# One wide TensorE product or two half-wide ones: splitting block-diagonal fp32 products by head

## The chip, the cores and the metric

The kernel runs on one core of a Trainium2 chip. The metric is the device time of one execution in microseconds. Three runs of the kernel before took 1160.96, 1162.03 and 1163.07 us, so the median is 1162.03 us.

## What is computed

One inference step of a single decoder layer for 256 prompt tokens and 8 sequences of 8 sampled tokens (320 token columns in all), in fp32. The part that the change touches is branch A, the RWKV-7 time mixing with 16 heads of 64 channels. Cut to what matters:

```python
z = h @ w_in                                   # [r | k | v | g_rwkv | u_pool | g_pool | gates]
def step(S, inp):                              # per head: S is 64x64, [value, key]
    r_t, w_t, k_t, v_t, a_t, b_t = inp
    sa = jnp.einsum('bhij,bhj->bhi', S, a_t)
    S = S * w_t[..., None, :] + sa[..., :, None] * b_t[..., None, :] + v_t[..., :, None] * k_t[..., None, :]
    o = jnp.einsum('bhij,bhj->bhi', S, r_t)
    return S, o
S, o = lax.scan(step, S0, xs)                  # over the tokens of each sequence
```

Around it stand the projections with 2048-row weights (`w_in`, `w_branch`, `w_out`, `w_ple_gate`), norms and gates.

## The kernel before

**Two kinds of matmul.** The large projections are cut into tiles of 128 output columns. Each tile is 16 k-tiles, and each k-tile is three matmuls of 128 stationary columns and 320 (or 328) moving token columns, in the `fp32r` type: high part by high part, high weight by low input, low weight by high input (`passes`, L1727 to L1729). They form a long dense stream. ScalarE casts the weights to their high part (L709), VectorE subtracts to get the low part (L1085), and the stream waits for both (`lo_ready`).

**Head pairs.** The 1024 RWKV channels are worked as eight pairs of heads, 128 partitions each. The recurrence is computed in chunks of 64 tokens: five chunks per pair (`G` = 5), four of the prompt (`GP` = 4) and one that holds the 8 x 8 sampled tokens. A pair's small matrices are fp32 and block diagonal: `flat(ABD, g)` is a 128 x 128 stationary operand with head 0 in rows and columns 0 to 63, head 1 in 64 to 127, and zeros elsewhere. One product with it serves both heads, and head h's result lands in output partitions 64h to 64h+63. The moving operand has 64 columns, in one case (L1863, the initial states of the sampled sequences) 80, in the scores (L1869, L1874) 128.

**The order on TensorE** is written out by hand in `mix(r, q)`, once per pair, while `Stream(q)` feeds k-tiles of the next pair's six projection tiles in between. `st.advance(n)` issues n k-tiles, that is 3n matmuls of the stream. Per pair: 25 k-tiles, the bonus sum (L1854), 3 k-tiles, eight products with the states (L1863), ten score products (L1869, L1874), 31 k-tiles, eight transposes, then two levels of `products(n)` (L1882, four products each) and `update(n)` (L1889, four each), which invert a triangular matrix, with 3 and 2 k-tiles behind them. Then comes a chain over the four prompt chunks, in each of which the right-hand side (L1915 to L1921), 2 k-tiles, the solution (L1927, L1929), 1 k-tile, and the new state (L1932, L1934) follow each other. At the end stand the outputs of all five chunks (L1945 to L1950), a product of 512 columns for the sampled states (L1958, L1959), and the group norm's sums.

**VectorE** takes part in each step of this chain: it multiplies the scores by masks (L1317, L1326), works the small inverses (L1324 to L1400), masks and adds the products (L1423, L1433), and in the chain copies the right-hand side (L1439) and the solution (L1444, L1448) out and scales the state (L1458, L1461). The queue of VectorE is written by hand as well; the low parts of the weights (`go(j)`, L1085) stand at fixed places between these steps. ScalarE spreads results into block-diagonal form (L847 to L900).

**Waits.** TensorE signals a group through its last matmul (`last.then_inc`), and waits before a group for the operands that VectorE or ScalarE makes.

Of the kernel before, what the change touches and what calls it, by code (L numbers as in the profile page):

```python
# [30 lines left out]
P = 128  # L31
# [7 lines left out]
TB = 8  # L39
T = TP + NB * TB  # L40
TS = T + NB
C = 64
BLK = 32
G = T // C
# [126 lines left out]
def build(nc, x_prompt, x_sample, state_wkv, state_shift, state_pool, p_prompt, p_sample, norm_pre, norm_post,  # L171
# [3 lines left out]
    with ExitStack() as ctx:  # L175
# [4 lines left out]
        def at(word, name, shape, dt=F32):  # L180
            size = int(np.prod(shape[1:])) * (2 if dt == BF16 else 4)
            used[name] = (word, word + (size + 3) // 4)
            return nc.alloc_sbuf_tensor_at(name, list(shape), dt, offset=base + 4 * word)
# [58 lines left out]
        aBD = r1.take("aBD", [P, G, 2, C])  # L242
# [3 lines left out]
        ABD = r1.take("ABD", [P, G, 2, C])  # L246
        AKBD = r1.take("AKBD", [P, G, 2, C])
        YBD = r1.take("YBD", [P, G, 2, C])
        BtBD = r1.take("BtBD", [P, GP, 2, C])
        KtBD = r1.take("KtBD", [P, GP, 2, C])  # L250
        VtBD = r1.take("VtBD", [P, G, 2, C])
        ZaBD = r1.take("ZaBD", [P, 2, C])
        EndBD = r1.take("EndBD", [P, 2, C])
        S0T = r1.take("S0T", [P, NB, P])
        S0n = r1.take("S0n", [P, NB, C])
        S0D = r1.take("S0D", [P, NB, C])
        UBD, SBD, XBD = bBD, kBD, vBD
# [12 lines left out]
        ar = r1.take("ar", [P, 2, T])  # L270
        Y = r1.take("Y", [P, G, C])
        Tm = r1.take("Tm", [P, G, C])
        ARB = r1.take("ARB", [P, G, C])
        ARK = r1.take("ARK", [P, G, C])
        Vs = r1.take("Vs", [P, G, C])
        Us = r1.take("Us", [P, G, C])
        Am = Us
        Ss = r1.take("Ss", [P, G, C])
        Sd = r1.take("Sd", [P, C])
        RHS = r1.take("RHS", [P, 2, C])  # L280
        Zs = r1.take("Zs", [P, 2, C])
# [6 lines left out]
        zr = at(used["Y"][0], "zr", [P, NB, 2 * TB + C])  # L288
# [101 lines left out]
        x1h = at(used["hh"][0], "x1h", [P, KT * T], F32R)  # L390
        x1l = at(used["hl"][0], "x1l", [P, KT * T], F32R)
        end = max(b for _, b in used.values())
        room = (nc.sbuf_usable_end if not callable(nc.sbuf_usable_end) else nc.sbuf_usable_end())
        assert base + 4 * end <= room, (base + 4 * end, room)
# [5 lines left out]
        B01, B23, B45 = [ctx.enter_context(nc.psum_tensor(f"wide{i}", [P, 1024], F32)) for i in range(3)]  # L400
        B = [w[:, 512 * i:512 * (i + 1)] for w in (B01, B23, B45) for i in range(2)]
# [17 lines left out]
        s = sems  # L419

        def cfs(name):
            a, b = CF[name]
            return cf[:, a:b]
# [5 lines left out]
        ident, istk, ones2, meand = [cfs(n) for n in ("ident", "istk", "ones2", "meand")]  # L429

        def half(q):
            return slice(HD * q, HD * q + HD)
# [5 lines left out]
        def flat(t, g):  # L438

            return t[:, g].rearrange("p h c -> p (h c)")  # L440

        def tok(g):
            return slice(C * g, C * g + C)
# [1277 lines left out]
        def _(pe):  # L1721
            M = nc.tensor
# [21 lines left out]
            def transpose(out, in_):  # L1744
                rows = in_.shape[0]
                return M.transpose(out, in_, ident[0:rows, 0:rows])  # L1746


            pe.wait_ge(s["const_in"], 16)
            for _ in range(WARM):  # L1750
# [3 lines left out]
            for t in range(3):  # L1754
# [8 lines left out]
                for c in range(4):  # L1763
                    if t:
                        pe.wait_ge(s["hT_done"], 4 * (t - 1) + c + 1)
                    for k in range(4):
                        col = P * (4 * c + k)
                        last = M.matmul(B[c][:, P * k:P * k + n], rows_of[:, col:col + P], scales[0:n, t - 1, 0:n],
                                        start=True, stop=True) if t else transpose(B[c][:, P * k:P * k + n], rows_of[:, col:col + P])
# [21 lines left out]
            def key_sum(r, bank, hi, lo):  # L1791
                pe.wait_ge(s["ksq_lo"], r + 1)
                M.matmul(bank[:, 0:T], ones_r[:, :], hi[:, :], start=True, stop=False)
                M.matmul(bank[:, 0:T], ones_r[:, :], lo[:, :], start=False, stop=True).then_inc(s["kk_ps"], 1)
# [21 lines left out]
            for j in range(1, CH_FIRST):  # L1816
# [8 lines left out]
                for n in [2 * k + m for k in MAP_TILES[j] for m in range(2)]:  # L1825
# [3 lines left out]
                             start=k == 0, stop=k == KT - 1).then_inc(s["xw_used"], 1)  # L1829
# [18 lines left out]
            def mix(r, q):  # L1848
# [11 lines left out]
                pe.wait_ge(s["dpl_ready"], r + 1)  # L1860
                pe.wait_ge(s["s0t_ready"], r * 2 + 2)
                for b in range(NB):
                    last = M.matmul(B45[:, P * b:P * b + 2 * TB + C], S0T[:, b, :], zr[:, b, :], start=True, stop=True)  # L1863
                last.then_inc(s["z_ps"], 1)

                pe.wait_ge(s["bbd_ready"], r * 2 + 2)
# [1 line left out]
                for g in range(G):  # L1868
                    last = M.matmul(B01[:, P * g:P * (g + 1)].rearrange("p (a c) -> p a c", a=2), flat(bBD, g),  # L1869
                                    ar[:, :, tok(g)], start=True, stop=True)  # L1870
                last.then_inc(s["score_ps"], 1)
                pe.wait_ge(s["bv_ready"], r + 1)
                for g in range(G):
                    last = M.matmul(B23[:, P * g:P * (g + 1)].rearrange("p (a c) -> p a c", a=2), flat(kBD, g),  # L1874
                                    ar[:, :, tok(g)], start=True, stop=True)
# [3 lines left out]
                def products(n):  # L1879
                    pe.wait_ge(s["y_ready"], r * (LEVELS + 1) + n + 1)  # L1880
                    for g in range(GP):
                        last = M.matmul(B[0][:, tok(g)], flat(ABD, g), Y[:, g, :], start=True, stop=True)  # L1882
                    last.then_inc(s["t_ps"], 1)

                def update(n):
                    pe.wait_ge(s["t_ready"], r * LEVELS + n + 1)
                    pe.wait_ge(s["x_ready"], r * (2 * LEVELS) + 2 * n + 2)
                    for g in range(GP):
                        last = M.matmul(B[1][:, tok(g)], flat(XBD, g), Tm[:, g, :], start=True, stop=True)  # L1889
                    last.then_inc(s["m_ps"], 1)  # L1890

                def turned_keys():
# [17 lines left out]
                for n in range(2):  # L1910
                    last = transpose(B[5][:, P * n:P * (n + 1)], tail4[:, n].rearrange("p h c -> p (h c)"))
                last.then_inc(s["tail_ps"], 1)

                for g in range(GP):
                    M.matmul(B[2][:, 0:C], flat(AKBD, g), Vs[:, g, :], start=True, stop=g == 0)  # L1915
                    if g == 0:
                        M.matmul(B[2][:, C:2 * C], flat(AKBD, G - 1), Vs[:, G - 1, :], start=True, stop=False)
                        last = M.matmul(B[2][:, C:2 * C], ZaBD[:, :, :].rearrange("p h c -> p (h c)"), istk, start=False, stop=True)
                    else:
                        pe.wait_ge(s["s_ready"], r * GP + g)  # L1920
                        last = M.matmul(B[2][:, 0:C], flat(aBD, g), Ss[:, g - 1, :], start=False, stop=True)  # L1921
                    last.then_inc(s["rhs_ps"], 1)
                    st.advance(AFTER["chain_rhs"])
                    if g == 0:
                        pe.wait_ge(s["ybd_ready"], r * 2 + 2)
                    pe.wait_ge(s["rhs_ready"], r * GP + g + 1)
                    last = M.matmul(B[3][:, 0:C], flat(YBD, g), RHS[:, 0, :], start=True, stop=True)  # L1927
                    if g == 0:
                        last = M.matmul(B[3][:, C:2 * C], flat(YBD, G - 1), RHS[:, 1, :], start=True, stop=True)  # L1929
                    last.then_inc(s["u_ps"], 1)  # L1930
                    st.advance(AFTER["chain_u"])
                    M.matmul(B[0][:, 0:C], flat(KtBD, g), Vs[:, g, :], start=True, stop=False)  # L1932
                    pe.wait_ge(s["u_ready"], r * GP + g + 1)
                    M.matmul(B[0][:, 0:C], flat(BtBD, g), Us[:, g, :], start=False, stop=True).then_inc(s["s_ps"], 1)  # L1934
                    if g == 0 and not isinstance(q, int):
                        key_sum(q, B[1], keys_h, keys_l)
                    else:
                        st.advance(AFTER["chain_state"] if g < GP - 1 else AFTER["chain_end"])

                pe.wait_ge(s["ubd_ready"], r * 2 + 2)  # L1940
                for g in range(G):
                    if g == 1:
                        pe.wait_ge(s["sbd_ready"], r * 2 + 2)
                    o = B[4][:, tok(g)]
                    M.matmul(o, flat(VtBD, g), ARK[:, g, :], start=True, stop=False)  # L1945
                    if g == G - 1:
                        M.matmul(o, ident, Zs[:, 1, :], start=False, stop=False)
                    elif g:
                        M.matmul(o, flat(SBD, g - 1), ar[:, 1, tok(g)], start=False, stop=False)
                    last = M.matmul(o, flat(UBD, g), ARB[:, g, :], start=False, stop=True)  # L1950
                last.then_inc(s["o_ps"], 1)

                pe.wait_ge(s["endbd_ready"], r * 2 + 2)
# [29 lines left out]
            with pe.Fori(1, PAIRS) as q:  # L1983
                mix(q - 1, q)
            mix(PAIRS - 1, PAIRS)


# [35 lines left out]
            for k in range(8):  # L2023
                w = NB * BUF
                last = transpose(B[k // 4][:, w * (k % 4):w * (k % 4 + 1)], spt[:, P * k:P * (k + 1)])
# [151 lines left out]
```

## Time and profile before

| | kernel before |
|---|---|
| median of three runs | 1162.03 us |
| span of the profiled execution | 1162.2 us |
| TensorE matmul busy, records | 1143.0 us (98%), 7826 |
| TensorE weight load busy | 1113.6 us (96%) |
| VectorE busy | 815.9 us (70%) |
| ScalarE busy | 524.9 us (45%) |
| chain of waits, share of TensorE | 89% |
| granted TensorE clock, mean | 0.998 |

The profile is of one execution. The head pairs fill the stretch from about 89 to about 600 us; before it stands the loading and turning of the inputs, behind it the second branch, the merge, the output projection and the gate. PE is the matmul side of TensorE and PEld its weight loads, each with its own records. A matmul's recorded time is from its issue to its modelled end, so that records of matmuls overlap; distances between starts say more than means.

### The profile page before, as it was taken

Reading aid. Unit: us, or ns where it says so; the run is one execution under the profiler, and the core shown is the slowest. Engines: PE = TensorE matmul, PEld = TensorE weight load, DVE = VectorE, ACT = ScalarE, POOL = GpSimd, SP = SyncE. Lnnn points to the kernel's source line nnn. Section 1 sums busy time; section 2 is a strip of 40 time slices with the busy share of each in tenths; the row PEclk is TensorE's granted clock in tenths of the full one; section 3 lists DMA queues with packets and bytes.
Section 4 is the critical chain, followed back from the end, with each engine's and each line's share of the span. In section 5 each row is a group of like instructions: output and inputs, shape, how many; then the busy total and the mean of one; then the engine's idle time right before and its main releaser. Section 6 shows DMA issues by size and latency. Waiting matters only on the chain.

```text
span 1162.2 us, 22008 instructions
## 1 busy us (share of the span) xinstructions
PE 1143.0 (98%) x7826; PEld 1113.6 (96%) x7826; DVE 815.9 (70%) x1727; ACT 524.9 (45%) x888; POOL 148.9 (13%) x251
## 2 busy tenths in 40 slices
PE   6999999999999999999999999999999999999998
PEld 6889999999999999999999999999999999989998
DVE  5979898889898898988679644444444487775442
ACT  5444645546474636455363333333333243354332
POOL 2322131204031121211050000000000500000000
PEclk9999999999999999999999999999999999999999
DMA  9714433434334334343464555545555975515551
GB/s 242 189 37 122 119 103 112 109 108 113 108 101 120 100 103 118 103 114 97 118 184 126 157 152 144 147 142 162 144 146 156 259 196 156 148 56 158 161 163 42
DMA packets 279707, 155.08 MB, mean 133 GB/s; under 512 B 7717, under 2 KB 275661, under 8 KB 279012
## 3 DMA queue, kind: packets, MB, share of 16 engines
q1 hardware_dynamic: 272528, 139.65, 43.2%
q0 software_dynamic: 6992, 14.87, 5.1%
q8 instruction: 25, 0.41, 0.2%
q14 instruction: 14, 0.11, 0.0%
q10 hardware_dynamic: 148, 0.04, 0.0%
HBM read 149.15 MB, written 5.61 MB: 133 GB/s over the span
## 4 chain that ended last, share of the span: by engine, by line
PE 89%; DVE 5%; DMA 3%; issue 2%; ACT 1%; SPq 0%; DVEq 0%; ACTq 0%
PE acc L1727 19%; PE acc L1728 18%; PE acc L1729 18%; PE wide L1729 5%; PE wide L1728 5%; PE wide L1727 5%; DVE wl L1085 2%; PE wide L1828 2%; PE wide L2112 1%; PE wide L1746 1%; DMA wraw<-in_w_out 1%; PE wide L1882 1%; PE wide L1863 1%; PE wide L1950 1%; DMA xt<-in_x_prompt 1%
## 5 line engine op out<-in xcount | busy, mean ns | idle before, releaser
L1085 DVE TENSOR_TENSOR wl<-wraw,wh 128x1024 fp32r<-128x1024 f32 x256 | 317.6, 1249 | 167.0 <-ACT wh L709 164.6
L709 ACT CAST wh<-wraw 128x1024 fp32r<-128x1024 f32 x256 | 266.9, 1048 | 217.8 <-PE acc L1729 125.7
L1727 PE MATMUL acc<-hh,wh 128*128 128x320 f32 (+1 forms) x1084 | 348.9, 322 | 2.4 <-DVE hl L1171 1.9
L1728 PE MATMUL acc<-hl,wh 128*128 128x320 f32 (+1 forms) x1084 | 336.5, 310 | 0.0
L1729 PE MATMUL acc<-hh,wl 128*128 128x320 f32 (+1 forms) x1084 | 335.9, 310 | 0.0
L1727 PEld LDWEIGHTS acc<-hh,wh 128*128 128x128 f32 x1084 | 204.4, 189 | 3.7 <-DVE hl L1171 2.4
L1728 PEld LDWEIGHTS acc<-hl,wh 128*128 128x128 f32 x1084 | 204.1, 188 | 0.3
L1729 PEld LDWEIGHTS acc<-hh,wl 128*128 128x128 f32 x1084 | 204.0, 188 | 0.0
L1727 PE MATMUL acc<-x1h,wh 128*128 128x320 f32 x256 | 81.0, 316 | 0.0
L1727 PE MATMUL acc<-mh,wh 128*128 128x320 f32 x256 | 79.4, 310 | 1.5 <-DVE wl L1085 1.5
L1729 PE MATMUL acc<-x1h,wl 128*128 128x320 f32 x256 | 79.1, 309 | 0.0
L1729 PE MATMUL acc<-mh,wl 128*128 128x320 f32 x256 | 79.1, 309 | 0.0
L1728 PE MATMUL acc<-ml,wh 128*128 128x320 f32 x256 | 79.1, 309 | 0.0
L1728 PE MATMUL acc<-x1l,wh 128*128 128x320 f32 x256 | 79.1, 309 | 0.0
L1729 PE MATMUL wide<-hh,wl 128*128 128x320 f32 x192 | 59.5, 310 | 0.0
L1728 PE MATMUL wide<-hl,wh 128*128 128x320 f32 x192 | 59.3, 309 | 0.0
L1727 PE MATMUL wide<-hh,wh 128*128 128x320 f32 x192 | 59.2, 308 | 0.0
L1727 PEld LDWEIGHTS acc<-mh,wh 128*128 128x128 f32 x256 | 48.1, 188 | 1.9 <-DVE wl L1085 1.8
L1728 PEld LDWEIGHTS acc<-x1l,wh 128*128 128x128 f32 x256 | 48.1, 188 | 0.2
L1727 PEld LDWEIGHTS acc<-x1h,wh 128*128 128x128 f32 x256 | 48.1, 188 | 0.2
L1728 PEld LDWEIGHTS acc<-ml,wh 128*128 128x128 f32 x256 | 48.1, 188 | 0.0
L1729 PEld LDWEIGHTS acc<-mh,wl 128*128 128x128 f32 x256 | 48.1, 188 | 0.0
(424 smaller groups left out, 2099.5 us busy)
## 6 DMA issues: line engine op xcount, KB each, us to landing
wraw<-in_w_in SPq DMA_DIRECT2D x160, 512.0 KB, 3.8
wraw<-in_w_branch SPq DMA_DIRECT2D x32, 512.0 KB, 3.9
wraw<-in_w_out SPq DMA_DIRECT2D x32, 512.0 KB, 4.6
wraw<-in_w_ple_gate SPq DMA_DIRECT2D x32, 512.0 KB, 4.1
xt<-in_x_prompt SPq DMA_DIRECT2D x2, 1024.0 KB, 6.8
S0n<-in_state_wkv POOLq DMA_DIRECT2D x64, 32.0 KB, 4.3
out<-so POOLq DMA_DIRECT2D x16, 128.0 KB, 3.6
xt<-in_x_prompt POOLq DMA_DIRECT2D x2, 1024.0 KB, 8.6
```

What stands on the lines that cost most here:

```text
L709: A.copy(wh[:, slot, :], wraw[:, slot, :]).then_inc(s["hi_ready"], 1)
L1085: V.tensor_tensor(wl[:, slot, :], wraw[:, slot, :], wh[:, slot, :].bitcast(F32), ALU.subtract).then_inc(s["lo_ready"], 1)
L1727: M.matmul(out[:, 0:width], wh[:, slot, wcol], hi, start=first, stop=False)
L1728: M.matmul(out[:, 0:width], wh[:, slot, wcol], lo, start=False, stop=False)
L1729: return M.matmul(out[:, 0:width], wl[:, slot, wcol], hi, start=False, stop=last)
L1746: return M.transpose(out, in_, ident[0:rows, 0:rows])
L1828: M.matmul(B[n % 2][0:RANK, 0:T], (lw1, la1)[n % 2][:, k, :], xw[:, n % 4, :], start=k == 0, stop=k == KT - 1).then_inc(s["xw_used"], 1)
L1863: last = M.matmul(B45[:, P * b:P * b + 2 * TB + C], S0T[:, b, :], zr[:, b, :], start=True, stop=True)
L1882: last = M.matmul(B[0][:, tok(g)], flat(ABD, g), Y[:, g, :], start=True, stop=True)
L1950: last = M.matmul(o, flat(UBD, g), ARB[:, g, :], start=False, stop=True)
L2112: last = M.matmul(B[i % 4][:, 0:T], embedding_weights(i)[:, P * k:P * (k + 1)], pT[:, k, :], start=k == 0, stop=k == 1)
```

## The change

A helper `by_head` issues a product twice, for output partitions 0 to 63 and 64 to 127, each time with the 64 stationary columns of that head and with all 128 rows and the same moving operand. It stands in for the single matmul at fifteen places, all in `mix`. Matmuls with 128 or more moving columns, the transposes, the stream and every wait and signal are as before: where a result carried a signal, the second of the two matmuls carries it.

```diff
+            def by_head(out, heads, rhs, start, stop):
+
+                for h in range(2):
+                    last = M.matmul(out[half(h)], heads[:, half(h)], rhs, start=start, stop=stop)
+                return last
...
-                    last = M.matmul(B45[:, P * b:P * b + 2 * TB + C], S0T[:, b, :], zr[:, b, :], start=True, stop=True)
+                    last = by_head(B45[:, P * b:P * b + 2 * TB + C], S0T[:, b, :], zr[:, b, :], True, True)
...
-                        last = M.matmul(B[0][:, tok(g)], flat(ABD, g), Y[:, g, :], start=True, stop=True)
+                        last = by_head(B[0][:, tok(g)], flat(ABD, g), Y[:, g, :], True, True)
...
-                        last = M.matmul(B[1][:, tok(g)], flat(XBD, g), Tm[:, g, :], start=True, stop=True)
+                        last = by_head(B[1][:, tok(g)], flat(XBD, g), Tm[:, g, :], True, True)
...
-                    M.matmul(B[2][:, 0:C], flat(AKBD, g), Vs[:, g, :], start=True, stop=g == 0)
+                    by_head(B[2][:, 0:C], flat(AKBD, g), Vs[:, g, :], True, g == 0)
                     if g == 0:
-                        M.matmul(B[2][:, C:2 * C], flat(AKBD, G - 1), Vs[:, G - 1, :], start=True, stop=False)
-                        last = M.matmul(B[2][:, C:2 * C], ZaBD[:, :, :].rearrange("p h c -> p (h c)"), istk, start=False, stop=True)
+                        by_head(B[2][:, C:2 * C], flat(AKBD, G - 1), Vs[:, G - 1, :], True, False)
+                        last = by_head(B[2][:, C:2 * C], ZaBD[:, :, :].rearrange("p h c -> p (h c)"), istk, False, True)
                     else:
                         pe.wait_ge(s["s_ready"], r * GP + g)
-                        last = M.matmul(B[2][:, 0:C], flat(aBD, g), Ss[:, g - 1, :], start=False, stop=True)
+                        last = by_head(B[2][:, 0:C], flat(aBD, g), Ss[:, g - 1, :], False, True)
...
-                    last = M.matmul(B[3][:, 0:C], flat(YBD, g), RHS[:, 0, :], start=True, stop=True)
+                    last = by_head(B[3][:, 0:C], flat(YBD, g), RHS[:, 0, :], True, True)
                     if g == 0:
-                        last = M.matmul(B[3][:, C:2 * C], flat(YBD, G - 1), RHS[:, 1, :], start=True, stop=True)
+                        last = by_head(B[3][:, C:2 * C], flat(YBD, G - 1), RHS[:, 1, :], True, True)
...
-                    M.matmul(B[0][:, 0:C], flat(KtBD, g), Vs[:, g, :], start=True, stop=False)
+                    by_head(B[0][:, 0:C], flat(KtBD, g), Vs[:, g, :], True, False)
                     pe.wait_ge(s["u_ready"], r * GP + g + 1)
-                    M.matmul(B[0][:, 0:C], flat(BtBD, g), Us[:, g, :], start=False, stop=True).then_inc(s["s_ps"], 1)
+                    by_head(B[0][:, 0:C], flat(BtBD, g), Us[:, g, :], False, True).then_inc(s["s_ps"], 1)
...
-                    M.matmul(o, flat(VtBD, g), ARK[:, g, :], start=True, stop=False)
+                    by_head(o, flat(VtBD, g), ARK[:, g, :], True, False)
                     if g == G - 1:
-                        M.matmul(o, ident, Zs[:, 1, :], start=False, stop=False)
+                        by_head(o, ident, Zs[:, 1, :], False, False)
                     elif g:
-                        M.matmul(o, flat(SBD, g - 1), ar[:, 1, tok(g)], start=False, stop=False)
-                    last = M.matmul(o, flat(UBD, g), ARB[:, g, :], start=False, stop=True)
+                        by_head(o, flat(SBD, g - 1), ar[:, 1, tok(g)], False, False)
+                    last = by_head(o, flat(UBD, g), ARB[:, g, :], False, True)
```

## Rows read from the trace of the kernel before

**Rows 1.** The page, busy us (share of the span) xinstructions, by engine.
```profile
PE 1143.0 (98%) x7826; PEld 1113.6 (96%) x7826; DVE 815.9 (70%) x1727; ACT 524.9 (45%) x888; POOL 148.9 (13%) x251
```

**Rows 2.** Stretches of time, one pair and seven pairs; columns in the first line.
```profile
core 0: us, PE busy (x) PEld busy (x) DVE busy (x) ACT busy (x) POOL busy (x), PEclk, DMA share, GB/s
...
217.50:281.90 64.40, 64.31 (x464) 62.91 (x464) 56.38 (x157) 35.58 (x70) 12.75 (x21) 1.00 0.39 108
...
sum 448.70, PE 447.89 PEld 437.90 DVE 392.50 ACT 249.24 POOL 92.21; mean PE 63.98 PEld 62.56 DVE 56.07 ACT 35.61 POOL 13.17
```

**Rows 3.** VectorE's waits, 88.8 to 537.5 us: in total, times, longest.
```profile
DVE Us L1448 <- PE wide L1927: 13.2, 21, 0.9
DVE Us L1444 <- PE wide L1929: 7.2, 7, 1.0
DVE bv L1309 <- PE wide L1855: 6.5, 7, 1.2
DVE RHS L1439 <- PE wide L1921: 5.3, 14, 0.6
DVE Tm L1317 <- PE wide L1869: 4.7, 6, 0.8
DVE Tm L1423 <- PE wide L1882: 1.9, 6, 0.3
DVE RHS L1439 <- PE wide L1918: 1.5, 7, 0.2
```

**Rows 4.** Matmul groups by line and form; busy us, mean ns of one.
```profile
L1882 PE MATMUL wide<-Y,ABD 128*128 128x64 f32 x128 | 16.9, 275 | 0.9 <-DVE Y L1433 0.2
...
L1947 PE MATMUL wide<-Zs,cf 128*128 128x64 f32 x16 | 3.1, 275 | 0.0
```

**Rows 5.** Timeline of the gate stage, PE: start us, us, what.
```profile
1079.98 0.31 PE L1729 MATMUL acc<-x1h,wl 128*128 128x320 f32 x1
...
1082.62 0.31 PE L1729 MATMUL acc<-x1h,wl 128*128 128x320 f32 x1
1082.77 0.49 PE L1746 MATMUL wide<-cf,yo 128*128 128x128 f32 x3
...
1083.25 0.31 PE L1728 MATMUL acc<-x1l,wh 128*128 128x320 f32 x1
```

**Rows 6.** Timeline around one product of L1927, first pair.
```profile
121.03 0.31 PE L1729 MATMUL acc<-hh,wl 128*128 128x320 f32 x1
...
121.18 0.33 PE L1927 MATMUL wide<-RHS,YBD 128*128 128x64 f32 x2
...
121.32 0.39 PE L1727 MATMUL acc<-hh,wh 128*128 128x320 f32 x1
...
121.55 0.30 PE L1728 MATMUL acc<-hl,wh 128*128 128x320 f32 x1
```

**Rows 7.** Timeline around four products of L1889, first pair, PE.
```profile
109.99 0.31 PE L1729 MATMUL acc<-hh,wl 128*128 128x320 f32 x1
110.14 1.00 PE L1889 MATMUL wide<-Tm,vBD 128*128 128x64 f32 x8
...
111.18 0.31 PE L1728 MATMUL acc<-hl,wh 128*128 128x320 f32 x1
```

**Rows 8.** Weight loads by form (mean ns), and the timeline of fp32 products L1828.
```profile
L1889 PEld LDWEIGHTS wide<-Tm,vBD 128*128 128x128 f32 x128 | 15.9, 191 | 0.0
...
L1828 PEld LDWEIGHTS wide<-xw,la 128*96 128x96 f32 x32 | 5.2, 163 | 3.4 <-DVE xw L1214 0.2
...
70.29 0.70 PE L1828 MATMUL wide<-xw,la 128*96 128x320 f32 x2
...
70.83 0.70 PE L1828 MATMUL wide<-xw,lw 128*96 128x320 f32 x2
```

**Rows 9.** Timeline: a load and its product after a wait; a load in the stream.
```profile
88.84 1.86 PEld L1863 LDWEIGHTS wide<-zr,S0T 128*128 128x128 f32 x16 [0.48 <-issue]
88.87 1.98 PE L1863 MATMUL wide<-zr,S0T 128*128 128x80 f32 x16 [0.24 <-issue]
...
1082.47 0.31 PE L1728 MATMUL acc<-x1l,wh 128*128 128x320 f32 x1
1082.47 0.19 PEld L1729 LDWEIGHTS acc<-x1h,wl 128*128 128x128 f32 x1
```

**Rows 10.** Weight loads by form: the token transposes with 64 columns.
```profile
L1746 PEld LDWEIGHTS wide<-cf,yo 128*64 128x64 f32 x16 | 1.8, 109 | 0.0
```

## Prediction

> **What bounds the kernel now.** I read the busy shares first: TensorE's matmul row covers 98% of the span [rows 1]. The page's forty slices only say where to look, so I went on to the eight head pairs, cut into stretches of one pair each. In such a stretch of 64.4 us matmuls are busy for 64.31 us at a granted clock of 1.00, and VectorE for 56.4 us [rows 2]. So TensorE is the engine that never rests, yet VectorE has at most 8 us of air. The waits of VectorE in this stage say what that air is: 5.8 us per pair (the seven rows of [rows 3] add up to 40.3 us over seven pairs) are waits for TensorE, nearly all for products that the change touches or for filler work in front of them. TensorE hardly waits for anyone. A nanosecond more on TensorE is therefore paid in full; a nanosecond less is paid back only as far as VectorE follows.
>
> **What one touched product costs.** The profile has two matmul records and two weight loads for each fp32 product: the fifteen lines that change own 960 records, 120 per pair, so 60 products per pair and 480 in all (the largest and one of the smallest groups: [rows 4]). Their mean of 275 ns is a latency, not a price, since they overlap. The price I take from the gaps that they tear into the stream of wide matmuls. Those follow each other every 2.64 us / 18 = 146.7 ns (from 1079.98 to 1082.62, [rows 5]). One product of L1927 between L1729 at 121.03 and L1728 at 121.55 makes 520 ns where two steps of the stream would take 293: 227 ns, 113 for each of its two passes [rows 6]. Four products of L1889 make 1190 ns between 109.99 and 111.18: less 293, that is 897 ns, 112 per pass, 224 per product [rows 7]. What fills the 112 ns? The moving side doesn't: an fp32 pass of 320 columns comes every 270 ns (540 ns for two, [rows 8]), 0.84 ns per column, so 64 columns need 54 ns and 80 need 67. The other thing in a pass is its weight load. A load of 128 columns is recorded with 191 ns, one of 96 columns with 163 [rows 8]: 28 ns for 32 columns, 0.87 ns per column, 112 ns for 128. So these passes are bound by their load, and the moving half of the work hides under it.
>
> **The change, part by part.** Nothing is added on VectorE, ScalarE, GpSimd or the DMA queues, no wait is added, and each group still gives its signal on its last matmul. Every touched product becomes four passes of 64 stationary columns, two per head. The new weight load moves half as much: 64 x 0.87 = 56 ns (54 to 58, the first with 0.84 ns per column, the second if a fixed 5 ns of the 112 stays). Products of L1869, L1874 (128 moving columns), L1958 (512) and all transposes stay as they are. What four passes cost depends on one thing that no row of the old kernel shows: whether head 1, whose weights go to the other half of the array's columns, runs beside head 0 or behind it.
> If behind: 4 x 56 = 224 ns for a product of 64 columns and 4 x 67 = 268 for one of 80.
> If beside: 2 x 56 = 112 and 2 x 67 = 134 at best. The issue of instructions sets another floor: a product is issued 30 ns after its load and the next load can follow within 10 ns (at 1082.47, [rows 9]), so four pairs take some 4 x 32 = 128 ns. As matmuls are issued in order (head 0 twice, then head 1 twice), the two heads can't overlap perfectly; I take 124 ns for 64 columns and 140 for 80, inside the bounds 112 and 224.
>
> **Going from the full array to half of it and back.** Each pair has 18 groups of touched products between other work (one of L1863, four of L1882/L1889, twelve in the chain, one of outputs), so 144 groups with a change in front and one behind. The nearest rows are the token transposes near the end: two with 128 stationary columns and one with 64 [rows 10], between wide matmuls [rows 5]. From 1082.62 to 1083.25 are 630 ns, less 293 that is 337 for three; three passes of 128 moving columns at 0.84 ns take 323. So both changes together cost 14 ns, 144 x 14 = 2.0 us. I keep 0 and 2 x 80 ns per group (80 ns: the part of a load record of 191 ns that is more than its 112, [rows 8]) as bounds, 0 to 23 us, and take 2.0, since the row shows the very thing.
> The Trainium skill (TensorEngine Tiling, Key Properties) says that changing the tiling mode drains the engine, which speaks against this change; the 14 ns above show almost nothing of a drain, and by the rule with 80 ns a side the sum would be 21 us worse.
>
> **The sum.** Beside each other, TensorE gains per pair 52 x (223 - 124) + 8 x (223 - 140) - 18 x 14 ns = 5.15 + 0.66 - 0.25 = 5.56 us, 44 us in all. VectorE follows only in part. Its 40.3 us of waits fall in two kinds. In the chain (L1439, L1444, L1448) it waits over filler matmuls that stay, and each round shortens just by its products: 22 products x 99 ns = 2.2 us per pair. Outside the chain, the waits of L1309, L1317, L1423 and the one of L1439 for L1918 (6.5 + 4.7 + 1.9 + 1.5 = 14.6 us, 2.1 us per pair) can vanish, because TensorE then arrives first; behind them VectorE runs without a gap, and it is what is late next. Together 4.3 us per pair, 34 us over eight. From the profiled execution's 1162.2 us, which is as good as the median of 1162.03, this gives 1128 us.
>
> **The rivals.**
> *One head after the other (slower).* In the wide stream each load starts with the matmul before it (both at 1082.47, [rows 9]), never earlier, so TensorE may hold one load at a time whatever half of the array it aims at. Then passes of 64 columns add 416 x (4 x 56 - 223) = 0.4 us, those of 80 add 64 x (268 - 223) = 2.9 us, and the changes of shape 2.0 us: +5 us, 1167.5. With 54 ns per pass it is +2 us (1164), with 58 ns +9 us (1171). It decides from the point where two 64-column loads can't be under way together: with loads at 56 ns in a row there is nothing left to gain. For it speaks that the old trace never has two loads streaming at once; against it, that it never had two that could.
> *The load is no longer hidden (much slower).* If a load for one half waits for the matmul of the other, a pass costs 56 + 54 ns, a product 440, which is 480 x 217 = 104 us more, and 2 us for the changes of shape: 1268. If only each change of half shows the 80 ns, it is 960 x 80 = 77 us on top of the first rival, 1245; if only the changes of shape do, 21 us on top, 1188. Against it: in the full array loads run under the matmul before them, and the transposes pay 14 ns.
> The Trainium skill (TensorE: Matmul & The Clock Gate, Part 3, The mechanism) has it that loads overlap running matmuls only when their row groups differ, and both heads use all 128 rows. That would be this rival, 1268. The trace disagrees in the full array, where loads of all rows start with the matmul before them [rows 9]. TensorEngine Tiling (Key Properties) of the same Trainium skill says that different tiles load and multiply in parallel, which would be my forecast; no row here shows it.
> *VectorE doesn't bind.* If the whole 44 us come through, 1118; if the heads overlap only half as well, about 1145.
> *The change does nothing.* Loads of 64 columns that cost exactly half, with 80-column products hidden: within 2 us of 1162. This is a thin case.
>
> **How the numbers follow.** Side by side, with all its shades (1116 to 1146): 0.52, because the halves share neither weights nor output partitions and the load is what binds. One after the other: 0.35, of which 0.07 within 0.2% and the rest slower. Load exposed: 0.12. The last 0.01 is nothing at all. So faster 0.52, same 0.08, slower 0.40; 0.2% (2.3 us) is about what a measurement of this kernel can tell from no change. The prediction is the time of the likeliest case, 1128 us. Its own range is 1116 to 1146. The range for 8 in 10 must reach the first rival, so 1116 to 1171; it leaves out the exposed loads.
>
> **What the new profile would show.** Loads of 64 columns recorded with about 191 - 56 = 135 ns. A lone product of L1927 tearing a gap of about 124 to 140 ns into the wide stream if the heads run side by side, 224 to 240 if not, over 400 if loads are exposed. Starts of the second head's loads before the first head's last matmul is through. Waits of TensorE for VectorE (at L1882, L1889, L1927), now nearly absent, of around 1 us per pair. VectorE busier than 90% of a shortened pair of some 59.5 us, with the waits of L1309 and L1317 gone. The prediction is wrong if the pair still takes 64 us or more: then the loads went one by one.

## The result and the profile after

The kernel after takes 1165.45 us (median of 14 runs, 1164.32 to 1167.75), the kernel before 1162.96 us over as many runs beside it. The ratio is 1.0029 with a 95% interval of 1.0021 to 1.0037: slower, by 2.4 to 4.3 us (2.5 between the two medians). The profiled execution of after has a span of 1164.7 us against 1162.2.

The engines' busy time from the page, to be laid beside [rows 1] (PE is the matmul side, PEld the weight loads):

```profile
PE 1142.5 (98%) x8786; PEld 1076.3 (92%) x8786; DVE 814.5 (70%) x1727; ACT 525.5 (45%) x888; POOL 144.9 (12%) x251
```

There are 960 more matmuls and as many more loads, as the change says, yet TensorE's busy time did not rise, and its loads are busy for 37 us less. So the records don't say that TensorE is slower because it works more. A stretch of nearly the same length as the one pair in [rows 2]:

```profile
core 0: us, PE busy (x) PEld busy (x) DVE busy (x) ACT busy (x) POOL busy (x), PEclk, DMA share, GB/s
217.60:281.90 64.30, 63.65 (x579) 57.53 (x578) 55.63 (x155) 35.33 (x70) 12.85 (x21) 1.00 0.39 108
```

Loads now cover 57.5 us of the stretch where they covered 62.9, and matmuls leave 0.65 us free where they left 0.09. The granted clock is unchanged (1.00). Something puts holes into a stream that had almost none. The timeline shows them. First one product of the chain's solution (L1927 before, [rows 6]; now L1751, the line of the helper), then four products of `update` ([rows 7] before), first pair, TensorE alone:

```profile
121.50 0.31 PE L1729 MATMUL acc<-hh,wl 128*128 128x320 f32 x1
121.74 0.34 PE L1751 MATMUL wide<-RHS,YBD 128*64 128x64 f32 x4
122.00 0.41 PE L1727 MATMUL acc<-hh,wh 128*128 128x320 f32 x1
122.25 0.30 PE L1728 MATMUL acc<-hl,wh 128*128 128x320 f32 x1
```
```profile
110.16 0.31 PE L1729 MATMUL acc<-hh,wl 128*128 128x320 f32 x1
110.39 0.55 PEld L1751 LDWEIGHTS wide<-Tm,vBD 128*64 128x64 f32 x16 [0.19 <-issue]
110.39 0.69 PE L1751 MATMUL wide<-Tm,vBD 128*64 128x64 f32 x16
111.01 0.19 PEld L1727 LDWEIGHTS acc<-hh,wh 128*128 128x128 f32 x1
111.01 0.41 PE L1727 MATMUL acc<-hh,wh 128*128 128x320 f32 x1
111.12 0.19 PEld L1728 LDWEIGHTS acc<-hl,wh 128*128 128x128 f32 x1
111.26 0.31 PE L1728 MATMUL acc<-hl,wh 128*128 128x320 f32 x1
```

One product now tears a gap of 121.50 to 122.25, 750 ns, into the stream; less two steps of 146.7 ns that is 457 ns, where it was 227. Four products: 1100 ns less 293 are 807, where they were 897. So one product costs twice what it did and four cost less. Two groups give a line: (807 - 457) / 3 = 117 ns for each further product, and 457 - 117 = 340 ns that a group pays once. This second part, the same however many products a group holds, is called the toll below. The load before a group shows where a part of it lies. In the old kernel the first load of the same group starts with the wide matmul before it:

```profile
109.99 1.01 PEld L1889 LDWEIGHTS wide<-Tm,vBD 128*128 128x128 f32 x8
```

Here the first load starts at 110.39, 0.23 us after the last wide matmul began, and the row puts 0.19 us of idle time on the load side down to nothing but issue. On the way back the first wide load, at 111.01, starts no earlier than its matmul, and the next one follows 0.11 us later. The starts around the single product divide its toll: 93 ns more than a step of the stream in front of it (121.50 to 121.74), 143 ns more than the product's own 117 until the next wide matmul (122.00), and 103 ns more than a step until the one behind that (122.25), 339 together.

In the outputs of the same pair a product of two heads follows the last one every 117 ns (twelve of them from 131.45 to 132.85 are 1400 ns; three are shown):

```profile
131.68 0.29 PE L1751 MATMUL wide<-ar,kBD 128*64 128x64 f32 x4
131.80 0.29 PE L1751 MATMUL wide<-ARB,bBD 128*64 128x64 f32 x4
131.91 0.29 PE L1751 MATMUL wide<-ARK,VtBD 128*64 128x64 f32 x4
```

Four loads and four matmuls of half the width in 117 ns, where the prediction had 224 for the two heads behind each other: the heads do run side by side. The loads of 64 columns are recorded with 137 ns. Last, what the other engines waited for, 88 to 540 us (us in total, times, longest), beside [rows 3]:

```profile
DVE Us L1448 <- PE wide L1751: 18.6, 21, 1.1
DVE Us L1444 <- PE wide L1751: 8.2, 7, 1.2
DVE bv L1309 <- PE wide L1861: 6.8, 7, 1.2
DVE RHS L1439 <- PE wide L1751: 6.5, 14, 0.7
```
```profile
PE wide L1969 <- DVE O_l L1472: 4.2, 7, 0.6
```

In the chain VectorE waits longer than before (18.6 us for L1448, was 13.2), and TensorE waits 0.6 us per pair behind the outputs, at the group norm's mean, for the low part of the outputs (L1472), where its matmuls did not wait.

### The profile page after: what moved, and what is told of

The parts are those of the page before. It is cut to its first block, busy times and chain, and to the rows that moved or that the text cites. A ratio compares the mean times of both kernels' runs of the same rounds, so it can differ in the third digit from the quotient of the medians.

```text
span 1164.7 us, 23928 instructions
## 1 busy us (share of the span) xinstructions
PE 1142.5 (98%) x8786; PEld 1076.3 (92%) x8786; DVE 814.5 (70%) x1727; ACT 525.5 (45%) x888; POOL 144.9 (12%) x251
## 4 chain that ended last, share of the span: by engine, by line
PE 89%; DVE 6%; issue 2%; DMA 1%; ACT 0%; SPq 0%; DVEq 0%; ACTq 0%
PE acc L1727 21%; PE acc L1728 19%; PE acc L1729 19%; PE wide L1751 6%; PE wide L1729 5%; PE wide L1728 5%; PE wide L1727 5%; PE wide L1834 1%; PE wide L2118 1%; DVE wl L1085 1%; PE wide L1746 1%; PE wide L1875 1%; DMA xt<-in_x_prompt 1%; PE wide L2017 1%; PE wide L1880 1%
## 5 line engine op out<-in xcount | busy, mean ns | idle before, releaser
L1085 DVE TENSOR_TENSOR wl<-wraw,wh 128x1024 fp32r<-128x1024 f32 x256 | 315.0, 1239 | 165.1 <-ACT wh L709 163.0
L1727 PE MATMUL acc<-hh,wh 128*128 128x320 f32 (+1 forms) x1084 | 351.7, 324 | 2.4 <-DVE hl L1171 1.9
L1727 PEld LDWEIGHTS acc<-hh,wh 128*128 128x128 f32 x1084 | 203.7, 188 | 11.8 <-DVE hl L1171 2.4
L1727 PE MATMUL acc<-x1h,wh 128*128 128x320 f32 x256 | 81.0, 316 | 0.0
L1727 PE MATMUL acc<-mh,wh 128*128 128x320 f32 x256 | 79.3, 310 | 0.0
L1727 PE MATMUL wide<-hh,wh 128*128 128x320 f32 x192 | 59.2, 308 | 0.0
L1727 PEld LDWEIGHTS acc<-x1h,wh 128*128 128x128 f32 x256 | 48.1, 188 | 0.2
L1727 PEld LDWEIGHTS acc<-mh,wh 128*128 128x128 f32 x256 | 48.0, 188 | 0.1
```

Source lines behind the costliest of these rows:

```text
L1085: V.tensor_tensor(wl[:, slot, :], wraw[:, slot, :], wh[:, slot, :].bitcast(F32), ALU.subtract).then_inc(s["lo_ready"], 1)
L1727: M.matmul(out[:, 0:width], wh[:, slot, wcol], hi, start=first, stop=False)
```

## Experiments

My theory after the comparison: two half-wide products run beside each other and save 107 ns per product of 64 columns, but each group pays a toll of about 340 ns because the array changes its shape (from one matmul over all its columns to two over half of them, and back) before and behind it. The rivals: the added instructions cost time; the toll belongs to one half of the array only; it belongs to the head pairs and not to the shape; and, for what is left, VectorE sets the pace. In all kernels below `whole` is the single matmul of the kernel before, under by_head's arguments.

**Long groups only.**

```diff
-                    by_head(B[2][:, 0:C], flat(AKBD, g), Vs[:, g, :], True, g == 0)
+                    whole(B[2][:, 0:C], flat(AKBD, g), Vs[:, g, :], True, g == 0)
```
and so for all eight products of the chain.

> Split by head only where four or more products stand together (L1863's eight, the four groups of four of products and update, the fourteen outputs); the chain keeps whole products. Theory now, that a group pays 345 ns for going to half-wide products and back and then 116 ns per product of 64 columns (138 for 80) in place of 223: per pair -330 ns at the states, 4 x -84 ns at the levels, -283 ns at the outputs (their -1150 ns is mostly lost to a wait for O_l behind them), together -0.95 us, 8 us in all: about 1155 us, ratio 0.993. Rival, that the added instructions themselves cost time in proportion (38 of 60 products are split): +1.6 us, ratio 1.001.

Measured: 1155.18 us, ratio 0.9935 (0.9921 to 0.9949). The full change with its short groups taken out is faster than both kernels. With 38 of 60 products split it has most of the added instructions, so these are not the cost.

**The chain only.** The same edit at the other seven places (states, levels, outputs), the chain by head.

> The other half: split by head only in the chain, where one to three products stand together. Theory of the price per group: one product 459 ns instead of 226, two 577 instead of 446, three 693 instead of 670; per pair 3 x 233 + 8 x 131 + 20 = 1.77 us, about 13 to 14 us in all: 1176 us, ratio 1.012. Rival of the price per instruction (22 of 60 products): +0.9 us, ratio 1.001. Both halves together must give what the full change gave.

Measured: 1175.46 us, ratio 1.0116 (1.0099 to 1.0134). The 22 products of the chain alone cost 13 us; with the toll they were worked out at 13 to 14. The two halves' ratios, -0.65% and +1.16%, make +0.51%, uncertain by about 0.2% to either side, and the full change gave +0.29%: the times alone hardly tell these apart. The length of one pair tells more, from the third states (the tile `wide<-zr,S0T`) to the fourth. It is 63.87 us before, 63.03 with the long groups, 65.49 with the chain, so -0.84 and +1.62, together +0.78 us; with the full change it is 64.39, +0.52. The difference of 0.26 us is close to what TensorE waits less for O_l (the low part of the outputs): 0.84 us per pair with the long groups alone (5.9 us over seven pairs, below), 0.60 in the full change (4.2 over seven). It fits that a pair made longer by the chain leaves VectorE more time.

**One head alone.** The kernel before, with the solution's product (L1927) of the second to fourth chunk issued for one head; the other head's part is left out.

```diff
-                    last = M.matmul(B[3][:, 0:C], flat(YBD, g), RHS[:, 0, :], start=True, stop=True)
+                    if g:
+                        last = M.matmul(B[3][half(0), 0:C], flat(YBD, g)[:, half(0)], RHS[:, 0, :], start=True, stop=True)
+                    else:
+                        last = M.matmul(B[3][:, 0:C], flat(YBD, g), RHS[:, 0, :], start=True, stop=True)
```

> Kernel before, but the product of L1927 for the second to fourth chunk is issued for head 0 alone (64 stationary columns, output partitions 0 to 63); head 1's part of it is left out, so its numbers are wrong. 24 such groups. Theory of the price per change of shape: two passes of 58 ns behind a 345 ns toll, about 460 ns per group in place of 226, some +5.6 us, 1168 us. Rival, that the first half of the array counts as the same shape, as the token transposes with 64 columns seemed to show (14 ns for both changes): about 130 ns per group, -2 us, 1160 us.

> The same with head 1 alone (output partitions 64 to 127), head 0's part left out. Theory of the price per change of shape: as for head 0, about 460 ns per group and 1168 us. Rival, that only the second half of the array needs the change: this kernel pays and the one with head 0 alone doesn't.

Measured: 1167.84 and 1169.43 us (one run each), beside 1162.51. The timelines of TensorE, first head 0 alone, then head 1 alone:

```profile
121.13 0.30 PE L1729 MATMUL acc<-hh,wl 128*128 128x320 f32 x1
121.37 0.33 PE L1937 MATMUL wide<-RHS,YBD 128*64 128x64 f32 x2
121.62 0.41 PE L1727 MATMUL acc<-hh,wh 128*128 128x320 f32 x1
121.88 0.31 PE L1728 MATMUL acc<-hl,wh 128*128 128x320 f32 x1
```
```profile
121.54 0.31 PE L1729 MATMUL acc<-hh,wl 128*128 128x320 f32 x1
121.78 0.33 PE L1937 MATMUL wide<-RHS,YBD 128*64 128x64 f32 x2
122.04 0.42 PE L1727 MATMUL acc<-hh,wh 128*128 128x320 f32 x1
122.29 0.31 PE L1728 MATMUL acc<-hl,wh 128*128 128x320 f32 x1
```

For head 0, 121.13 to 121.88 are 750 ns, 457 beyond the stream: within the 10 ns of the timeline what both heads cost together. Head 1 alone tears the same gap. A pair takes 64.50 us in both kernels, against 63.87 before, so the 1.6 us between the two single runs are no difference between the heads. Either half pays the toll, and the second head rides for nothing. Half the work takes as long as all of it, the plainest picture of "beside".

**A transpose turned into a product.** The prediction took 14 ns for the change of shape from token transposes with 64 stationary columns. Here the third one of each group becomes an ordinary fp32 product with the identity.

```diff
                 for t in range(3):
-                    last = transpose(B[2 + m][0:sizes[t], P * t:P * (t + 1)], yo[:, m, P * t:P * t + sizes[t]])
+                    if t == 2:
+                        last = M.matmul(B[2 + m][0:sizes[t], P * t:P * (t + 1)], yo[:, m, P * t:P * t + sizes[t]], ident,
+                                        start=True, stop=True)
+                    else:
+                        last = transpose(B[2 + m][0:sizes[t], P * t:P * (t + 1)], yo[:, m, P * t:P * t + sizes[t]])
```

> Kernel before, but in the gate stage the third token transpose of each of the 16 groups (64 stationary columns, 128 moving) is issued as an ordinary fp32 product with the identity, two passes, instead of as a transpose. Theory that the toll for changing the array's shape belongs to ordinary products and that a transpose with 64 columns never changed the shape: a group costs 345 + 213 + 218 = 776 ns in place of 335, 16 groups +7 us, 1169.5 us. Rival, that the toll isn't about shape but about something in the head pairs: 213 + 218 = 431 ns, +1.5 us, 1164 us.

Measured: 1170.16 us, beside 1162.06. The timeline of one group, to be laid beside the last three of [rows 5]:

```profile
1092.20 0.31 PE L1729 MATMUL acc<-x1h,wl 128*128 128x320 f32 x1
1092.35 0.38 PE L1746 MATMUL wide<-cf,yo 128*128 128x128 f32 x2
1092.66 0.43 PE L2106 MATMUL wide<-cf,yo 128*64 128x128 f32 x2
...
1093.28 0.31 PE L1728 MATMUL acc<-x1l,wh 128*128 128x320 f32 x1
```

From the wide matmul at 1092.20 to the second one behind are 1080 ns, 787 beyond the stream, where 776 were worked out with the toll and 431 without. The very place that showed 14 ns shows the full toll as soon as its 64 columns are a product and not a transpose. This kernel also puts a product right behind a transpose, which could be a price of its own. The kernel before shows that it isn't, in the full array: at the end of the first pair's outputs a transpose of 128 columns stands between two fp32 products, 220 ns behind the start of the one (the price of that product) and 120 ns in front of the other.

```profile
132.28 0.39 PE L1950 MATMUL wide<-ARB,bBD 128*128 128x64 f32 x2
132.50 0.28 PE L1746 MATMUL wide<-cf,EndBD 128*128 128x128 f32 x1
132.62 1.02 PE L1958 MATMUL wide<-xpB,bBD 128*128 128x512 f32 x2
```

That an fp32 transpose does not go with split columns is also what the Trainium skill states (TensorEngine Tiling, Gotcha 2: Feature Incompatibilities). The 337 ns for the three transposes agree with it. With it the old row could have been read otherwise: not as a half-wide product at all, but as a transpose in the full array.

**Where the outputs' gain goes.** In the kernel with the long groups only, TensorE stands still behind the outputs (first the waits, 88 to 540 us, then the timeline of the first pair):

```profile
PE wide L1972 <- DVE O_l L1472: 5.9, 7, 0.8
```
```profile
132.38 1.02 PE L1968 MATMUL wide<-xpK,VtBD 128*128 128x512 f32 x2
134.25 0.42 PE L1972 MATMUL wide<-O_h,dev_r 128*128 128x320 f32 x1 [0.85 <-DVE O_l L1472]
```

The outputs finish 1.15 us earlier (the transpose behind them starts at 131.35, before at 132.50), but the mean behind them needs their low part from VectorE, which is no earlier (L1472 starts at 133.71, before at 133.66). The next kernel moves two k-tiles of the stream in front of that wait; the control moves them in the kernel before.

```diff
+                st.advance(AFTER["outputs"])
                 pe.wait_ge(s["sum_lo"], r * 3 + 2)
                 M.matmul(B[5][:, 0:T], dev_r[:, :], O_h[:, :], start=True, stop=False)
```
with `outputs=2` in the table `AFTER`.

> The kernel that splits only the long groups, with two k-tiles of the stream (880 ns) moved ahead of the wait for O_l behind the outputs. TensorE waits there for O_l, 0.84 us seven times. Theory that this wait is where the outputs' gain went: another 5 to 6 us, 1149 us, ratio 0.989. Rival, that VectorE sets the pace of a pair by now: nothing, 1155 us, and the wait turns up elsewhere.

> Control for the last one: the kernel before with the two k-tiles moved and nothing split. TensorE hardly waits for O_l there (none of its matmul idle time is put down to it), so no change: ratio between 0.999 and 1.001 by both theories.

Measured: 1150.18 us, ratio 0.9901 (0.9886 to 0.9916), and for the control 1162.35 us, ratio 1.0001 (0.9992 to 1.0010). The wait of 0.85 us is gone and its time is gained: a pair takes 62.12 us instead of 63.03. The filler alone gives nothing, with 63.86 us per pair, as before. VectorE's waits in this kernel, 88 to 540 us, show what it lost against [rows 3]:

```profile
DVE Us L1448 <- PE wide L1755: 13.2, 21, 0.9
DVE Us L1444 <- PE wide L1755: 7.2, 7, 1.0
DVE RHS L1439 <- PE wide L1755: 6.5, 21, 0.6
...
DVE Tm L1317 <- PE wide L1878: 0.8, 2, 0.4
DVE bv L1309 <- PE wide L1864: 0.6, 2, 0.3
```

The waits of L1309 and L1317 outside the chain (11.2 us before) are down to 1.4 us, and those of the chain stay. They are the larger part of the 14.6 us that the prediction called free to go. A part of the fall comes from the filler alone: in the control L1309 waits 2.8 us where it waited 6.5, while L1317 keeps its 4.8.

**More changes of shape with fewer split products.** The kernel before, with nine of the fourteen outputs of a pair by head, so that the array changes five times per pair.

```diff
-                    M.matmul(o, flat(VtBD, g), ARK[:, g, :], start=True, stop=False)
+                    whole(o, flat(VtBD, g), ARK[:, g, :], True, False)
                     if g == G - 1:
-                        M.matmul(o, ident, Zs[:, 1, :], start=False, stop=False)
+                        by_head(o, ident, Zs[:, 1, :], False, False)
```
and by_head for the two kinds behind it.

> Kernel before, but of the fourteen outputs of a pair only the nine that follow the first of each chunk are split by head, so that five times per pair the array goes to half-wide products and back. Theory of 345 ns per change and back: 5 x 345 + 9 x 116 + 5 x 223 = 3884 ns in place of 3122, +0.76 us per pair, +6.1 us, 1168.6 us, ratio 1.005, though all fourteen split in one group save time. Rival, that the number of split products decides: nine of them save 9 x 107 ns per pair, -7.7 us, 1155 us.

Measured: 1166.48 us, ratio 1.0041 (1.0028 to 1.0055). Slower, as the number of changes says and against the number of split products, though 4.4 us instead of 6.1. The timeline shows the difference:

```profile
129.71 0.43 PE L1755 MATMUL wide<-ARK,VtBD 128*128 128x64 f32 x2
130.07 0.34 PE L1751 MATMUL wide<-ar,kBD 128*64 128x64 f32 x4
130.24 0.29 PE L1751 MATMUL wide<-ARB,bBD 128*64 128x64 f32 x4
130.46 0.43 PE L1755 MATMUL wide<-ARK,VtBD 128*128 128x64 f32 x2
```

A round of one whole and two split products takes 750 ns; less 223 and 2 x 117 it is 293 for going there and back. Between short products the toll is some 50 ns smaller than in the wide stream, and four of the five rounds lie there: 8 x 4 x 50 ns are 1.6 us of the 1.7 that were missed, as far as the median of five runs can tell.

**Products with 128 moving columns by head too**, on top of the long groups and the filler.

```diff
-                    last = M.matmul(B01[:, P * g:P * (g + 1)].rearrange("p (a c) -> p a c", a=2), flat(bBD, g),
-                                    ar[:, :, tok(g)], start=True, stop=True)
+                    last = by_head(B01[:, P * g:P * (g + 1)].rearrange("p (a c) -> p a c", a=2), flat(bBD, g),
+                                   ar[:, :, tok(g)], True, True)
```
and the same for `B23` and `kBD`.

> The long groups split, with the two k-tiles moved, and on top the ten score products of a pair with 128 moving columns (L1869, L1874) by head too; they stand right behind the eight with 80, so the number of changes of shape stays the same. Theory that the two heads load and multiply beside each other: a pass of 128 moving columns is bound by its moving side (109 ns) for both heads together, 218 ns per product in place of 223, -0.05 us per pair, so 1150 us as without it, ratio 0.990. Rival, that only the loads overlap and the moving sides of the two heads take turns: 436 ns per product, +2.1 us per pair, 1167 us.

Measured: 1149.55 us, ratio 0.9882 (0.9866 to 0.9899), by its interval not to be told from the kernel without; a pair takes 62.10 us where it took 62.12. In the third pair the five products of one half of the scores follow each other in 1090 ns, 218 each, the figure of the theory:

```profile
214.94 1.26 PE L1751 MATMUL wide<-ar,bBD 128*64 128x128 f32 x20
216.03 1.26 PE L1751 MATMUL wide<-ar,kBD 128*64 128x128 f32 x20
```

The moving sides of the two heads run at the same time as well, not only the loads; one after the other they would take 436 ns. So where the moving side binds there is nothing to lose and nothing to win, and products of 128 columns were rightly left alone.

## Why the prediction was wrong, point by point

The forecast was 1128 us and faster; it is 1165.45 us and slower, inside the range of 1116 to 1171 but on the other side.

- *What bounds the kernel: right.* TensorE was the engine without air, and the seven waits of VectorE are where a gain can go.
- *The price of an old product, bound by its load: right.* Products with half the columns per load go at 117 ns, close to the 112 of two loads of 56.
- *Side by side: right, and the size too.* 117 ns for a product of 64 columns, taken at 124; the floor of 128 ns that the prediction drew from the issue of instructions (and then went below by itself) does not hold. The loads' record of 137 ns was forecast with 135. The rival that one head runs behind the other fell, though the measured time is close to its 1167.5 us. Whoever had only the time would have believed it: a time that fits is no proof of the mechanism.
- *The rule of the Trainium skill (TensorE: Matmul & The Clock Gate, Part 3, The mechanism) that loads overlap running matmuls only when their row groups differ:* both heads use all rows. If loads and matmuls took turns, a product would need 2 x (56 + 54) = 220 ns even with the heads side by side, and it takes 117. Here the trace speaks against the Trainium skill.
- *Going to half of the array and back: wrong, and this is the step that failed.* It was taken at 14 ns per group from the token transposes, "since the row shows the very thing"; it measures 340 ns, 24 times as much. The row showed a transpose; the same columns as a product pay the toll in full. The Trainium skill's rule that changing the mode drains the engine (TensorEngine Tiling, Key Properties), which the prediction set aside for this row, was the right one. The upper bound of 160 ns was also too low. One account of the 340, an estimate and not shown, adds to its two tails of 80 ns the loads that then aren't ahead of their matmuls, half a load of 112 ns going in and 110 ns (111.01 to 111.12) coming back, which makes 326. The runs show where the time lies (93, 143 and 103 ns, above), not what each part is made of.
- *The sum.* With 340 in place of 14, 117 for a product of 64 columns and 138 for one of 80, the same formula gives 52 x 106 + 8 x 85 - 18 x 340 ns = 0.1 us gained per pair, so nothing. The pair got longer by 0.5 us (64.4 against 63.9 us from one pair's states to the next); the difference of 0.6 us is the size of the wait for O_l, in which half of the outputs' gain of 1.15 us went. By groups: a group of n products changes by 340 - 107 n ns, so it pays from four products on, and 12 of the 18 groups have one to three. The first seven pairs together got 4.3 us longer and the span only 2.5: behind the last states the new execution is 2.2 us shorter, of which 1.5 us are a single wait for a weight's low part (L1727 for L1085) that the profiled execution of the kernel before has and that of the control has not.
- *VectorE as what comes next: right in kind, missed in place.* The forecast let the waits of L1309 and L1317 vanish and kept those of the chain, and the kernel with filler shows just that. But it missed the one spot where VectorE's lateness costs TensorE, the mean behind the outputs. The old trace had a sign of it, on the load side only, where it cost nothing yet (88 to 540 us):

```profile
PEld wide L1963 <- DVE O_l L1472: 3.7, 7, 0.5
```

- *What would show it wrong.* I had written that a pair of 64 us would mean loads one by one. That was false: the pair takes 64.4 us and the heads run side by side. The gap of one product (457 ns) met another sign, "over 400 if loads are exposed", and that would have misled as well, since products inside a group come every 117 ns. Neither sign could tell a price per product from a price per group.

## What to carry to other kernels

Products whose stationary operand is block diagonal can be issued once per block, and the halves then load and multiply side by side; that halves the price where the weight load binds (few moving columns) and changes nothing where the moving side does. Every stretch of half-wide products cost some 290 to 340 ns here for changing the array's shape and back, so split only where four or more stand together, and count the groups before the products. And when a price rests on a row of another kind of instruction, a transpose for a product, keep the far bound open, with the loads in it that would no longer be ahead.

## What the runs showed of the hardware that was not expected

- Two products of 64 stationary columns, in the two halves of the array's columns, run at full speed beside each other, loads and moving sides alike: 117 ns for the pair of two-pass products with 64 moving columns, 218 ns with 128, 457 ns for a lone group with one head or with two.
- Changing between full and half-wide products and back costs 340 ns in a stream of matmuls with 320 moving columns and 293 ns between products with 64; the load of the first product behind a change isn't ahead of it.
- An fp32 transpose with 64 stationary columns does not change the shape (14 ns for the round trip), while an fp32 product with the same 64 columns does (787 ns for the group in place of 337).
